# Gate projections of a mixer: three of four weight chunks multiplied as fp32r halves, the low parts made by GpSimd

## The diff under test

Gates 2 to 5 keep their first chunk as whole fp32 and take chunks 1 to 3 in halves; GpSimd makes the low parts. The halves of the activations (GTH, HTL) are made by ScalarE and GpSimd after gate 0. GTH shares the memory of OT. The order of ScalarE and GpSimd around the gates is extended by the splits.

```diff
-        OT = sb("OT", [P, 8, S])
+        OT = nc.alloc_sbuf_tensor_at("OT", [P, 8, S], F32, offset=ot_at)
+        GTH = nc.alloc_sbuf_tensor_at("GTH", [P, KT, S], F32R, offset=ot_at)
...
-            def token_steps(tag, wname, l, act, K, c0, cols, low="dve", kstep=2):
+            def token_steps(tag, wname, l, act, K, c0, cols, low="dve", kstep=2, halves=None):
...
-                    n, w = chunk(tag, rows(wname, l, k0, kstep, c0, cols), kstep, cols, low)
+                    src = act
+                    if halves and k0:
+                        n, w = chunk(tag, rows(wname, l, k0, kstep, c0, cols), kstep, cols, "pool")
+                        src = halves
+                    else:
+                        n, w = chunk(tag, rows(wname, l, k0, kstep, c0, cols), kstep, cols, low)
...
+                gate_halves = (GTH, HTL)
...
                 level(l, 0)
+                pe.wait_ge(sem["gate_in"], l + 1)
                 for n in range(2, 6):
-                    token_out(("gate", l, n), "w_in", l, HTF, KT, 3360 + 512 * n, 512, low=None)
+                    token_out(("gate", l, n), "w_in", l, HTF, KT, 3360 + 512 * n, 512, low=None,
+                              halves=gate_halves)
                     level(l, 2 * n - 3)
...
+                pool.wait_ge(sem["gate_high"], l + 1)
+                for k in range(2):
+                    part = lambda t: t[:, 4 * k:4 * k + 4, :].rearrange("p a b -> p (a b)")
+                    ins = pool.tensor_tensor(part(HTL), part(HTF), part(GTH).bitcast(F32), ALU.subtract)
+                signal(ins, "gate_in", l + 1)
+                split_to(split_before["gate", l, 5, 1])
                 wait_full(pool, ("ho", l, 1))
...
+                full("y", l, 3)
+                for k in range(2):
+                    part = lambda t: t[:, 4 * k:4 * k + 4, :].rearrange("p a b -> p (a b)")
+                    ins = copy(part(GTH), part(HTF))
+                signal(ins, "gate_high", l + 1)
                 gate(1)
                 for n in range(2, 6):
 
+                    needed = split_before["gate", l, n, 1]
                     level_exps(2 * n - 3)
+                    split_to(needed - 1)
                     level_exps(2 * n - 2)
+                    split_to(needed)
                     if n == 4:
```

More of the change, by code:

```diff
@@ L74, in build @@
         ht_at, _ = nc.bump_sbuf(KT * S * 4)
+        ot_at, _ = nc.bump_sbuf(8 * S * 4)
         m_at, _ = nc.bump_sbuf(5760 * 4)
@@ L383, in token_steps @@
                         for k in range(kstep):
-                            m = product(ps[tt][:, 0:cols], act, w,
+                            m = product(ps[tt][:, 0:cols], src, w,
                                         lambda a: a[:, k0 + k, tt * P:tt * P + P], lambda b: b[:, k, :],
@@ L700, in _ @@
                     ssm_out(l, 3)
-                for n in range(2):
-                    if l == 0 and n == 1:
-                        ssm_out(l, 3)
-                    token_out(("gate", l, n), "w_in", l, HTF, KT, 3360 + 512 * n, 512, low=None)
+                gate_halves = (GTH, HTL)
+                token_out(("gate", l, 0), "w_in", l, HTF, KT, 3360, 512, low=None)
+                if l == 0:
+                    ssm_out(l, 3)
+                token_out(("gate", l, 1), "w_in", l, HTF, KT, 3360 + 512, 512, low=None)
                 level(l, 0)
+                pe.wait_ge(sem["gate_in"], l + 1)
                 for n in range(2, 6):
-                    token_out(("gate", l, n), "w_in", l, HTF, KT, 3360 + 512 * n, 512, low=None)
+                    token_out(("gate", l, n), "w_in", l, HTF, KT, 3360 + 512 * n, 512, low=None,
+                              halves=gate_halves)
                     level(l, 2 * n - 3)
```

## The program it belongs to

```python
h = rmsnorm(x, norm_mix[l])
(u_ssm, q_lat, kv_lat, k_rope, hg_q, hg_f, hg_i, hg_g, gate_logits) = jnp.split(h @ w_in[l], split_at, axis=-1)
y_ssm = s5_mixer(u_ssm, ...)
y_mla = mla_mixer(q_lat, kv_lat, k_rope, ...)
y_hg = hgrn2_mixer(hg_q, hg_f, hg_i, hg_g, ...)
gates = jax.nn.sigmoid(gate_logits.astype(jnp.float32)).reshape(bsz, s, N_BRANCH, D_MODEL)
merged = gates[:, :, 0] * y_ssm + gates[:, :, 1] * y_mla + gates[:, :, 2] * y_hg
x = x + merged @ w_out[l]
```

## Where the time went without the edit

| | |
|---|---|
| median of three runs | 1991.1 us (1990.04 to 1995.07) |
| the profiled execution's own time | 1996.68 us |
| its span | 1994.9 us |
| TensorE busy | 1862.7 us (93%) |
| VectorE busy | 1148.2 us (58%) |
| ScalarE busy | 878.7 us (44%) |
| GpSimd busy | 157.4 us (8%) |
| chain that ended last: line of the fp32r passes (L368) | 44% |
| chain that ended last: line of the whole fp32 products (L366) | 30% |
| a chunk of w_in, from issue to landing | 3.6 us |
| the gates from 802 to 888 us: TensorE busy | 86.00 of 86.00 us |
| the same: VectorE, ScalarE, GpSimd busy | 42.36, 35.57, 0.00 us |

### Its profile

The page is one execution under the profiler, slowest core; times in us unless marked ns, Lnnn a source line. Parts: engine busy times, 40 slices in busy tenths (PEclk is TensorE's granted clock), DMA queues, the critical chain, the costliest instruction groups (busy, mean ns, idle before and its releaser), DMA issues.

```text
span 1994.9 us, 26731 instructions
## 1 busy us (share of the span) xinstructions
PE 1862.7 (93%) x10021; PEld 1445.3 (72%) x10021; DVE 1148.2 (58%) x1794; ACT 878.7 (44%) x1434; POOL 157.4 (8%) x197
## 2 busy tenths in 40 slices
PE   7799999989999999999898999998899999889998
PEld 6465556578998866555666998746699884669987
DVE  6973535555557784445465445555566654556665
ACT  4213434355345512334445445425555552455554
POOL 4000003011000000001203000100400000040000
PEclk9899999999999999999999999999999999999999
DMA  5335443234555444444144655342256544225654
GB/s 155 106 108 143 121 145 129 100 106 148 169 181 179 116 122 145 137 127 153 59 152 114 186 181 185 111 137 74 85 173 187 164 153 128 84 85 170 180 164 143
DMA packets 192340, 274.58 MB, mean 138 GB/s; under 512 B 25608, under 2 KB 129524, under 8 KB 192212
## 3 DMA queue, kind: packets, MB, share of 16 engines
q1 hardware_dynamic: 191348, 269.86, 44.1%
q0 software_dynamic: 864, 3.02, 0.5%
HBM read 271.78 MB, written 1.05 MB: 137 GB/s over the span
## 4 chain that ended last, share of the span: by engine, by line
PE 84%; DVE 6%; ACT 5%; issue 3%; POOL 2%; DMA 0%; DVEq 0%; ACTq 0%; POOLq 0%
PE bank L368 44%; PE bank L366 30%; PE bank L589 1%; PE bank L510 1%; ACT XN L1307 1%; PE bank L518 1%; PE bank L897 1%; PE bank L489 1%; PE bank L629 1%; ACT WH L1267 1%; PE bank L768 1%; DVE WL L1034 1%; POOL WL L1034 1%; ACT HTH L1267 1%; PE bank L560 1%
## 5 line engine op out<-in xcount | busy, mean ns | idle before, releaser
L1267 ACT ACTIVATE WH<-W 128x1024 fp32r<-128x1024 f32 x328 | 347.5, 1060 | 423.8 <-PE bank L368 354.0
L1034 DVE TENSOR_TENSOR WL<-W,WH 128x1024 fp32r<-128x1024 f32 x288 | 357.4, 1241 | 297.3 <-ACT WH L1267 295.5
L368 PE MATMUL bank<-HTH,WH 128*128 128x256 f32 x1536 | 436.7, 284 | 8.6 <-DVE HTL L1794 6.1
L368 PE MATMUL bank<-HTH,WL 128*128 128x256 f32 x1536 | 435.4, 283 | 0.0
L368 PE MATMUL bank<-HTL,WH 128*128 128x256 f32 x1536 | 435.4, 283 | 0.0
L368 PEld LDWEIGHTS bank<-HTH,WH 128*128 128x128 f32 x1536 | 295.6, 192 | 10.5 <-issue 7.9
L368 PEld LDWEIGHTS bank<-HTL,WH 128*128 128x128 f32 x1536 | 295.5, 192 | 0.5 <-issue 0.5
L368 PEld LDWEIGHTS bank<-HTH,WL 128*128 128x128 f32 x1536 | 295.6, 192 | 0.0
L366 PE MATMUL bank<-W,HTF 128*128 128x512 f32 (+1 forms) x576 | 233.2, 562 | 14.2 <-issue 14.2
L368 PE MATMUL bank<-WH,HTH 128*128 128x512 f32 x544 | 219.8, 404 | 20.9 <-DVE HTL L1803 11.8
L368 PE MATMUL bank<-WH,HTL 128*128 128x512 f32 x544 | 215.8, 397 | 0.0
(11 more groups left out here) (373 smaller groups left out, 2143.6 us busy)
## 6 DMA issues: line engine op xcount, KB each, us to landing
W<-in_w_in SPq DMA_DIRECT2D x132, 512.0 KB, 3.6
W<-in_ffn_w_gate_up SPq DMA_DIRECT2D x176, 256.0 KB, 3.1
W<-in_w_up SPq DMA_DIRECT2D x176, 256.0 KB, 3.4
W<-in_ffn_w_down SPq DMA_DIRECT2D x44, 512.0 KB, 3.3
W<-in_w_down SPq DMA_DIRECT2D x44, 512.0 KB, 3.3
W<-in_w_out SPq DMA_DIRECT2D x32, 512.0 KB, 3.6
W<-in_ssm_w_glu SPq DMA_DIRECT2D x16, 512.0 KB, 3.6
W<-in_x_w_kv SPq DMA_DIRECT2D x16, 512.0 KB, 3.5
```

The costliest lines, as they stand in the source:

```text
L368: m = pe.matmul(out, at_a(a[x]), at_b(b[y]), start=(start and i == 0), stop=(stop and i == 2), skip_group_check=True)
L1034: eng.tensor_tensor(WL[:, m % HSLOTS, 0:width], W[:, n % RSLOTS, 0:width], h, ALU.subtract)\
L1267: copy = lambda dst, src, scale=1.0: act.activation(dst, src, ACT.Copy, scale=scale)
```

## A guess before measuring

The prediction took TensorE to bound the six gate projections of each mixer. Losses in gates 2, 3 and 4 against gate 5's gain, 2 x (1.2 + 1.3 + 1.3 - 2.2) = +3 us, gave 1994 us, range 1986 to 2003.

## Timing with the edit

The kernel now needs 0.89% more time.

The changed kernel takes 2008.9 us (2008.72 to 2010.33, four runs) where the kernel before, in runs beside it, takes 1990.6 us: a ratio of 1.0089, 95% interval 1.0071 to 1.0106. It is slower by about 18 us. The forecast was 1994 us, range 1986 to 2003.

A forecast was written before the change was run, and what follows sets the result against it.

The forecast's parts named there:

- TensorE bounds the stage, and twelve products in halves save 2.2 us per gate: Six gate projections per mixer: 96 products at 0.186 us less each, 17.9 us removed from TensorE, 2.2 us per gate.
- the row of 13.90 us: TensorE's gapless row of one gate's 16 products before the change, taken as 0.869 us per product.
- The third chunk comes late behind rotary work and exponentials, by 3.5 us in gates 3 and 4: Gate 3: third split chunk ready about 223.2, wanted at 219.7; loss 1.3 us, and as much in gate 4.
- Gate 2 was forecast to lose 1.2 us: Gate 2: ScalarE copies two chunks before evicting gate 1, some 2.6 us later; estimated loss 1.2 us.
- After the wait the chunk takes its own 2.73 us: Gate 3: TensorE's 2.73 us for the third split chunk follow its readiness, so the gate ends near 225.9, not 224.65.
- the forecast sum for the stage (+3): Gates 2 to 5, counted twice: 2 x (1.2 + 1.3 + 1.3 - 2.2) = +3 us.
- Gate 5 gains the full 2.2 us: Gate 5: exponentials end near 250.6, third split chunk ready at 254.2, wanted at 254.3; full 2.2 us gained.
- GpSimd and VectorE might slow each other: Risk named without a size: if GpSimd and VectorE slow each other, the time gets worse than the forecast sum.

## Review

### Why the prediction was wrong

The forecast, 1994 us and some 3 us slower than before, had the late chunk and its wait, and left out what the wait does to TensorE's clock.

The main cause of the slowdown: in gates 2, 3 and 4 of each layer TensorE stands still for about 3.6 us ahead of the third split chunk, the last of the gate's four weight chunks (six waits, 21.7 us in the trace of the changed kernel), because ScalarE copies that chunk only after the second pair of level exponentials; and after each wait TensorE runs at the lower clock for some 3 us, which costs another 8.5 us in all. Against that stand 17.0 us of passes saved. These three terms make 13 us of the 16.5 us by which the gates got longer; gate 5 adds 1 us, and each wait costs about 0.16 us more than its row says, since the record of the pass ahead of it runs that much past the pace. The rest was not traced. With the copy moved ahead of the exponentials and nothing else changed the kernel took 1985.8 us instead of 2008.9, below the 1990.6 to 1995.3 us of the kernel before; with the last chunk of each gate whole again it took 1980.8 us.

- **TensorE bounds the stage, and twelve products in halves save 2.2 us per gate.** This held. Where nothing waited (the chunk copied ahead of the exponentials, GpSimd's differences cut to 32 columns) a gate's period fell from 17.31 to 15.18 us. That is 0.178 us per product and not 0.186, 17.0 us in all and not 17.9: the forecast divided the row of 13.90 us by 16 products, but that row ends with the tail of its last product, and the level products followed the gate's start after 13.73 us.
- **The third chunk comes late behind rotary work and exponentials, by 3.5 us in gates 3 and 4.** This held: 3.6 us were measured in gate 3 of layer 1, and the exponentials ended 8.8 us into the gate, as worked out. Gate 2 was forecast to lose 1.2 us because ScalarE copies two chunks before it evicts gate 1, and that held too: ScalarE waited for the two chunks to land, the second exponentials ended 8.85 us into the gate instead of 6.03, and the wait was 3.6 and 3.7 us.
- **After the wait the chunk takes its own 2.73 us.** This step failed. It took 4.26 us. The forecast added the wait to TensorE's work as if the engine came back from it unchanged. The granted clock was 0.50 in the 2.8 us after the wait, 1.00 ahead of it, and the passes started 0.43 us apart instead of 0.23. With the wait filled by useless passes, the chunk as late and GpSimd as busy, the clock stayed at 1.00, the gates took 8.3 us less over both layers, and the time fell from 2008.9 to 2001.0 us. That these six gates lose 3.2 to 3.5 us each and not 1.2 to 1.3 is 12 of the 13 us between the forecast sum for the stage (+3) and the measured one (+16.5). The clock is 8.5 of these 12 us. The other 4 us stay when the wait is filled: gates 3 and 4 lose 1.8 to 1.9 us then, in part because the chunk was ready 12.6 us into the gate instead of 12.45 and the saving was smaller, and gate 2 loses 2.0 us.
- **Gate 5 gains the full 2.2 us.** It gained 1.65 and 1.67 us. The margin was 0.1 us by the forecast's own numbers, and GpSimd's difference took 2.65 us there instead of 2.44, so that chunk was late too: about 1 us less over both layers.
- **GpSimd and VectorE might slow each other.** They do, but in the changed kernel off the path: a VectorE difference of 128x1024 took 3.27 us beside GpSimd instead of 1.23, while the next thing to need it came later. It came onto the path only when the copy was moved early; then the level products waited 1.3 to 1.9 us in four gates, and the gates gained 5.3 us over both layers instead of 17.0.
- **The range.** It was built around the late chunk with little above it. A forecast that puts six waits of over 3 us on a TensorE that was busy without a break had to allow for a slower engine after each.

### What to carry to other kernels

When a forecast puts a new wait on a TensorE that was busy without a break, price it twice: the wait, and the passes behind it at the lower clock (here 3.6 us and about 1.4 us). When a split adds a copy to an engine with slack on average, look for the place of that copy in the engine's program, not at its length: 1.06 us of copy behind the wrong exponentials cost more than the whole split could gain. Where only one of several chunks is late, leave that one as it was: the other two alone gave 11.3 us in the gates.

### What the runs showed of the hardware

- **VectorE and GpSimd exclude each other in some pairs of operations.** A VectorE product of 128x128, both inputs in SBUF, took 2.37 us when it started 0.3 us into a GpSimd difference of 2.54 us (in the kernel with the third chunk's copy moved ahead of the exponentials), 0.29 us otherwise, and ended 0.15 us after the difference; with that difference cut to 32 columns it took 0.38 us. The Trainium skill (SBUF — State Buffer, SBUF: two separate sides) calls the shared pair of ports an exclusive lock held for the whole instruction, with the loser blocked, for a VectorE operation with two SBUF inputs against a GpSimd one that reads SBUF; the trace agrees, since the delay was the rest of the difference and not a share of its length.
- **The same wait may or may not lower the clock.** With the third chunk's copy moved ahead of the exponentials, a wait of 1.90 us in gate 4 of layer 0 was followed by a granted clock of 0.74 and 0.77 over 7 us, and one of 1.89 us in the same gate of layer 1 by 1.00. All six waits of about 3.6 us in the changed kernel were followed by slower passes, at once in layer 1, and after four to six passes at the full pace in layer 0. These are the two windows of the kernel with the copy moved early (granted clock third from the end):

```profile
243.30:248.00 4.70, 4.70 (x11) 2.19 (x10) 0.29 (x1) 4.59 (x6) 4.35 (x2) 0.77 0.00 0
...
860.60:866.00 5.40, 5.33 (x25) 3.41 (x26) 2.71 (x4) 5.21 (x8) 2.52 (x2) 1.00 0.00 2
```
